# Interleaving the projection of an SSD head group with the scan of the group before it

## What was changed

`xc` and `z_tok` get two buffers each, and the scratch area TMP is laid over the small buffers of the scan to make room. The projection is cut into four pieces, each with one 128-channel piece and the gate of one chunk. The pieces of group 0 stand ahead of the loop. Piece c of group g+1 is issued in the scan of group g, between the front of chunk c+1 and the back of chunk c. The bodies of `front` and `back` are as before.

```diff
-        xc = self.scr(A(4096), (128, 4, 512), BF16)
-        z_tok = self.scr(A(2048), (128, 4, 256), BF16)
+        xcs = [self.scr(A(4096), (128, 4, 512), BF16) for _ in range(2)]
+        z_toks = [self.scr(A(2048), (128, 4, 256), BF16) for _ in range(2)]
...
+        TMP = o[0]
         Mb = [self.scr(A(1024), (128, 4, 128), BF16) for _ in range(2)]
...
-        TMP = A(8192)
+        o[0] = max(o[0], TMP + 8192)
...
-            for g in range(8):
...
+            def proj_piece(g, q):
+                xc, z_tok = xcs[g % 2], z_toks[g % 2]
+                if q == 0:
+                    s_, slotA = self.slot()
+                    wA_ = slotA[:, 0:4096].rearrange("p (a b) -> p a b", a=8)
+                    P.dma("pool", wA_[:, :, 0:256], wv(2048 + g * 256, 256), "ring%d" % s_)
+                    P.dma("pool", wA_[:, :, 256:384], wv(4096 + g * 128, 128), "ring%d" % s_)
+                    P.dma("pool", wA_[:, :, 384:512], wv(5120 + g * 128, 128), "ring%d" % s_)
+                    wts[g] = (wA_, self.wload(wv(g * 256, 256), (128, 8, 256)))
+                wA, wz = wts[g]
+                qq = [2 * g, 2 * g + 1, 16 + g, 24 + g][q]
+                ps = self.acc()
+                for kc in range(8):
+                    self.mm(ps[:, :], wA[:, kc, q * 128:(q + 1) * 128], hT[:, kc, :], kc == 0, kc == 7)
+                pr = pre[q % 2]
+                ca = cacc[q % 2]
+                self.copy(pr[:, 0:3], HAL[:, qq, :])
+                self.copy(pr[:, 3:515], ps[:, :], eng="act")
+                self.copy(HAL[:, qq, :], pr[:, 512:515])
+                self.act(ca, pr[:, 3:515], AF.Identity, bias=convb[:, qq:qq + 1], scale=convw[:, 96 + qq:97 + qq])
+                for k in range(3):
+                    self.stt(ca, pr[:, k:k + 512], convw[:, k * 32 + qq:k * 32 + qq + 1], ca, ALU.mult, ALU.add)
+                self.act(xc[:, q, :], ca, AF.Silu)
+                c = q
+                ps = self.acc()
+                for kc in range(8):
+                    self.mm(ps[:, 0:256], hT[:, kc, c * 128:(c + 1) * 128], wz[:, kc, :], kc == 0, kc == 7)
+                self.act(z_tok[:, c, :], ps[:, 0:256], AF.Silu)
...
-                if STG >= 5:
-                    front(0)
+            if STG >= 5:
+                for q in range(4):
+                    proj_piece(0, q)
+                for g in range(8):
+                    tokmajor(g)
+                    front(g, 0)
                     for c in range(4):
                         if c < 3:
-                            front(c + 1)
-                        back(c)
+                            front(g, c + 1)
+                        if g < 7:
+                            proj_piece(g + 1, c)
+                        back(g, c)
```

More of the change, by code:

```diff
@@ L666, in mixer_ssd @@
         ssq = self.scr(A(64), (128, 4), F32)
-        TMP = A(8192)
+        o[0] = max(o[0], TMP + 8192)
+        assert o[0] <= self.SCRB, o[0]
         P.dma("sp", ng_bc, d["ssd_norm"].rearrange("a b -> (a b)")[occ * 2048:(occ + 1) * 2048].partition_broadcast(128), "sc0")
@@ L734, in mixer_ssd @@
                 st_()
-            for g in range(8):
[L736 to L758, removed]
-                for c in range(4):
[L760 to L766, removed]
@@ new lines, in mixer_ssd @@
+            v4 = lambda ap: ap.rearrange("p (a b) -> p a b", a=4)
+            wts = {}
+            def proj_piece(g, q):
[26 more added lines that the diff above has]
+                self.act(z_tok[:, c, :], ps[:, 0:256], AF.Silu)
@@ L767, in mixer_ssd, with tokmajor @@
+            def tokmajor(g):
+                xc = xcs[g % 2]
+                for c in range(4):
                     pt = self.pb[4 + c % 2]
@@ L775, in mixer_ssd @@
                     self.tt(xdec[:, c, :].rearrange("p (a b) -> p a b", a=4), xv, bc(wdec[:, c, g * 4:(g + 1) * 4], (128, 4, 64), 2), ALU.mult)
[L776 to L821, removed]
@@ L823, in mixer_ssd, with front @@
-                if STG >= 5:
-                    front(0)
+            def front(g, c):
+                xc = xcs[g % 2]
+                b = c % 2
+                cs = slice(c * 128, (c + 1) * 128)
+                pcb = self.pb[6 + c % 2]
+                self.mm(pcb[:, 0:128], xc[:, 2, cs], xc[:, 3, cs], True, True)
+                r1h = R1[b].rearrange("p a b -> p (a b)").bitcast(BF16).rearrange("p (h a b) -> p h a b", h=2, a=4)
+                self.tt(r1h[:, 0], bc(triB, (128, 4, 128), 1), bc(dhi[:, c, g * 4:(g + 1) * 4], (128, 4, 128), 2), ALU.mult, eng="pool")
+                self.tt(r1h[:, 1], bc(triB, (128, 4, 128), 1), bc(dlo[:, c, g * 4:(g + 1) * 4], (128, 4, 128), 2), ALU.mult, eng="pool")
+                psg = self.acc()
+                self.mm(psg[:, :], onesB, r1h[:, 0].rearrange("p a b -> p (a b)"), True, False)
+                self.mm(psg[:, :], onesB, r1h[:, 1].rearrange("p a b -> p (a b)"), False, False)
+                self.mm(psg[:, :], negI, SLb.rearrange("p a b -> p (a b)"), False, True)
+                for e in range(4):
+                    self.act(dec[b][:, e, :], psg[:, e * 128:(e + 1) * 128], AF.Exp, bias=nacs[:, c, g * 4 + e:g * 4 + e + 1], scale=1.0)
@@ new lines, in back @@
+            def back(g, c):
+                xc, z_tok = xcs[g % 2], z_toks[g % 2]
+                b = c % 2
+                cs = slice(c * 128, (c + 1) * 128)
+                pcb = self.pb[6 + c % 2]
+                self.tt(Mb[b], dec[b], bc(pcb[:, 0:128], (128, 4, 128), 1), ALU.mult)
+                py = self.acc()
+                for e in range(4):
+                    self.mm(py[:, e * 64:(e + 1) * 64], Mb[b][:, e, :], xdt[:, c, e * 64:(e + 1) * 64], True, True)
+                self.mm(py[:, 256:512], xc[:, 3, cs], stB[:, g, :], True, True)
+                pst = self.acc()
+                self.mm(pst[:, 0:256], B_tok[:, c, :], xdec[:, c, :], True, True)
+                self.tt(v4(stF[:, g, :]), v4(stF[:, g, :]), bc(cdec[:, c, g * 4:(g + 1) * 4], (128, 4, 64), 2), ALU.mult)
+                self.tt(stF[:, g, :], stF[:, g, :], pst[:, 0:256], ALU.add)
+                self.copy(stB[:, g, :], stF[:, g, :], eng="act")
+                self.tt(v4(t1[b]), v4(py[:, 256:512]), bc(eacs[:, c, g * 4:(g + 1) * 4], (128, 4, 64), 2), ALU.mult)
+                self.tt(t1[b], t1[b], py[:, 0:256], ALU.add)
+                self.tt(v4(yg[b]), v4(x_tok[:, c, :]), bc(Dh_bc[:, g * 4:(g + 1) * 4], (128, 4, 64), 2), ALU.mult, eng="pool")
+                self.tt(t1[b], t1[b], yg[b], ALU.add)
+                self.tt(yg[b], t1[b], z_tok[:, c, :], ALU.mult)
+                self.tt(t1[b], yg[b], yg[b], ALU.mult)
+                self.red(ssq[:, b:b + 1], t1[b])
+                self.act(ssq[:, 2 + b:3 + b], ssq[:, b:b + 1], AF.Ln, bias=self.epsc, scale=1.0 / 256.0)
+                self.act(ssq[:, 2 + b:3 + b], ssq[:, 2 + b:3 + b], AF.Exp, scale=-0.5)
+                self.stt(ynb[b], yg[b], ssq[:, 2 + b:3 + b], ng_bc[:, g * 256:(g + 1) * 256], ALU.mult, ALU.mult)
+                pt = self.pb[4 + c % 2]
+                ptb = pt[:, 0:256].bitcast(BF16)
+                for j in range(2):
+                    self.tr(ptb[:, j * 128:(j + 1) * 128], ynb[b][:, j * 128:(j + 1) * 128], self.identb)
+                self.copy(ynT[:, 2 * g:2 * g + 2, cs], ptb[:, 0:256].rearrange("p (a b) -> p a b", a=2), eng="act")
```

## What the kernel has to compute

```python
def ssd_mixer(h, w_in, conv_w, conv_b, dt_bias, a_log, d_skip, norm_g, w_out):
    ...
    z, xbc, dt = jnp.split(h @ w_in, [2048, 2048 + 4096], axis=-1)
    xbc = jax.nn.silu(causal_dwconv(xbc, conv_w, conv_b))      # 4 taps
    xs, bm, cm = jnp.split(xbc, [2048, 3072], axis=-1)
    dt = jax.nn.softplus(dt + dt_bias)
    ...
    decay = jnp.exp(jnp.where(tri, seg, -jnp.inf))
    cb = jnp.einsum('bclgn,bcsgn->bclsg', c_c, b_c)
    y_diag = jnp.einsum('bclsg,bclsge,bcsgep->bclgep', cb, decay, xdt)
    chunk_states = jnp.einsum('bclgn,bclge,bclgep->bcgepn', b_c, decay_to_end, xdt)
    # state = state * chunk_decay + chunk_states, chunk after chunk
    y = y_diag + y_off + x_c * d_skip
    y = y * jax.nn.silu(z)
    y = grouped_rms_norm(y, norm_g, 8)
    return y @ w_out
```

## Where the time went without the edit

| | before |
|---|---|
| time, median of 3 | 10669.15 us (10658.0 to 10800.35) |
| time of the profiled execution | 10456.83 us |
| its span, slowest core | 10455.5 us |
| PE / DVE / ACT / POOL busy | 55% / 47% / 35% / 17% |
| ACT table loads | 287, 1283 ns each |
| chain that ended last | PE 38%, DVE 23%, ACT 18%, issue 10%, DMA 10% |
| window 1045 to 1568 us (inside layer 0's SSD): PE, DVE, ACT, POOL busy | 230.63, 278.91, 188.26, 118.88 us of 523 |
| granted PE clock in that window | 0.60 |

### Profiler output for the unedited kernel

How to read it: one execution, slowest core, us unless ns; L and a number is a source line. 1 busy time by engine, 2 the same in 40 slices (tenths; PEclk the granted TensorE clock), 3 DMA queues, 4 the chain that set the end, 5 groups by cost and what they waited for, 6 DMA issues and landing times.

```text
span 10455.5 us, 108836 instructions; the slowest of 8 cores (10427.0 to 10455.5 us)
## 1 busy us (share of the span) xinstructions
PE 5773.9 (55%) x31342; PEld 2706.1 (26%) x31342; DVE 4964.3 (47%) x8640; ACT 3689.3 (35%) x7574; POOL 1750.5 (17%) x1735
## 2 busy tenths in 40 slices
PE   3444444447855588455555555558744444444588
PEld 2221222213321133232223232323311222121234
DVE  2555555553324433354555555453255555555432
ACT  1333333332226632233333333332133333333321
POOL 1212222220000000022212121200122221212100
PEclk8666656658876688666666666678855666565789
DMA  6222322225463254400000000114722322232344
GB/s 103 25 39 25 45 25 36 27 25 73 58 84 49 37 70 59 64 5 5 5 4 5 4 5 4 16 24 57 99 23 28 41 25 39 25 40 29 51 58 76
DMA packets 806050, 395.00 MB, mean 38 GB/s; under 512 B 478040, under 2 KB 801056, under 8 KB 805152
## 3 DMA queue, kind: packets, MB, share of 16 engines
q0 software_dynamic: 797744, 367.79, 28.8%
q1 hardware_dynamic: 7728, 20.26, 0.6%
HBM read 747.38 MB, written 8.39 MB: 72 GB/s over the span
## 4 chain that ended last, share of the span: by engine, by line
PE 38%; DVE 23%; ACT 18%; issue 10%; DMA 10%; DVEq 1%; ACTq 1%; POOL 0%; POOLq 0%; SPq 0%
PE pb L320 34%; ACT SCR L338 17%; DVE SCR L355 9%; DVE SCR L342 8%; DMA ring<-ssd_w_in 5%; PE pb L324 4%; DMA ring<-ada_w 2%; DVE SCR L366 2%; DVE SCR L614 2%; DVE XT L342 1%; ACT L338 1%; DMA ring<-ssd_w_out 1%; DVEq L157 1%; ACTq L157 1%; DVE SCR L362 0%
## 5 line engine op out<-in xcount | busy, mean ns | idle before, releaser
L320 PE MATMUL pb<-SCR,ring 128*128 128x512 bf16 (+1 forms) x13824 | 3431.3, 410 | 452.2 <-ACT SCR L338 273.5
L338 ACT ACTIVATE SCR<-pb 128x512 f32<-128x512 f32 (+7 forms) x3376 | 1441.6, 451 | 3868.7 <-PE pb L320 2858.3
L320 PEld LDWEIGHTS pb<-SCR,ring 128*128 128x128 bf16 (+1 forms) x13824 | 1425.5, 105 | 2369.0 <-issue 1019.2
L342 POOL TENSOR_TENSOR SCR<-SCR 128x512 bf16<-128x512 bf16 (+3 forms) x1152 | 1191.0, 1048 | 4319.7 <-ACT SCR L338 3215.6
L320 PE MATMUL pb<-SCR 128*128 128x64 bf16 (+5 forms) x6576 | 1102.2, 318 | 935.1 <-ACT SCR L338 751.1
L324 PE MATMUL pb<-CB,SCR 128*128 128x128 bf16 x3240 | 531.9, 298 | 1914.0 <-DVE SCR L355 1216.9
L338 ACT ACTIVATE SCR<-SCR 128x512 bf16<-128x512 f32 (+10 forms) x1836 | 1058.3, 582 | 1030.4 <-DVE SCR L362 368.7
L342 DVE TENSOR_TENSOR SCR<-SCR 128x256 f32<-128x256 f32 (+4 forms) x1725 | 941.9, 566 | 476.9 <-ACT SCR L338 368.8
L355 DVE SCALAR_TENSOR_TENSOR SCR<-pb,SCR 128x512 bf16<-128x512 f32 (+4 forms) x1184 | 692.0, 600 | 938.1 <-ACT SCR L338 537.9
L355 DVE SCALAR_TENSOR_TENSOR SCR<-SCR 128x512 f32<-128x512 f32 (+1 forms) x1024 | 781.7, 763 | 445.5 <-ACT SCR L338 392.2
L320 PEld LDWEIGHTS pb<-SCR 128*128 128x128 bf16 (+2 forms) x6576 | 549.4, 124 | 1471.8 <-issue 1434.7
(11 more groups left out here) (49 smaller groups left out, 2306.1 us busy)
## 6 DMA issues: line engine op xcount, KB each, us to landing
ring<-mlp_w POOLq DMA_DIRECT2D x128, 1024.0 KB, 9.7
ring<-ssd_w_in POOLq DMA_DIRECT2D x128, 512.0 KB, 6.1
ring<-ada_w POOLq DMA_DIRECT2D x48, 1024.0 KB, 22.1
ring<-ssd_w_in POOLq DMA_DIRECT2D x128, 256.0 KB, 4.3
ring<-ssd_w_out POOLq DMA_DIRECT2D x32, 1024.0 KB, 18.7
ring<-lru_w_in POOLq DMA_DIRECT2D x16, 1024.0 KB, 13.7
ring<-attn_w_qkv POOLq DMA_DIRECT2D x72, 128.0 KB, 3.5
SCR<-x SPq DMA_DIRECT2D x16, 512.0 KB, 3.6
```

Source lines behind the costliest of these rows:

```text
L320: self.P.op("pe", lambda: nc.tensor.matmul(out, lhsT=lhsT, rhs=rhs, start=start, stop=stop), [lhsT, rhs], [out])
L338: self.P.op("act", lambda: nc.scalar.activation(out=out, in_=in_, func=func, **kw), rd, [out])
L342: self.P.op(eng, lambda: e.tensor_tensor(out=out, in0=in0, in1=in1, op=op), [in0, in1], [out])
```

## Timing with the edit

Slower: a run takes 3.2% more time than it did.

| | before | after |
|---|---|---|
| time, median | 10656.94 us (10 runs, 10461.17 to 10832.86) | 11007.91 us (9 runs, 10842.7 to 11268.6) |
| time of the profiled execution | 10456.83 us | 10853.65 us |
| ACT busy, table loads | 3689.3 us, 287 | 4141.6 us, 623 |
| DVE busy | 4964.3 us | 4837.8 us |
| PE busy | 5773.9 us | 5818.5 us |

The ratio is 1.0324 (95% interval 1.0228 to 1.042): slower. In some executions the cores of one die or both run at a lower granted clock and take longer, so all kernel times from here on, medians excepted, are those of executions, or of cores, without that (10456.83 us before and 10842.7 us after, a difference of 386 us or 3.7%), and from the traces of the last two experiments, which are of such longer executions, only the SSD groups are read.

What follows compares the result with a forecast made beforehand. Latency of small operations across in-order DVE, ACT and PE queues bounds the state-space stages. A pipelined group takes 73 us against 62.7; 56 groups x 10 us add 560 us, giving 11200 us (10850 to 11530 in 8 of 10 cases).

Steps and rivals of the forecast that it cites:

- The direction: Whole kernel: slower by over 2% at chance 0.79, within 2% at 0.12, faster by over 2% at 0.09.
- the main step: Between two chunks: the piece queues behind transposes awaiting the norm multiply, so no overlap; next DVE operation 10 us later.
- the hidden weight transfer: Projection of a head group: the change hides the 3.7 us wait for weights.
- The reload: ACT in each chunk: Silu throws out the Exp and Ln table; its 1.28 us reload stands ahead of Ln.
- The chunk: Pipelined scan: first DVE operation at 10.4 us instead of 0.4 after the norm multiply; some 17.7 us a chunk.
- the piece's way from its first matmul to the taps: Each interleaved piece: first matmul over the copy and bias step to the taps, 5.3 us.
- from the norm multiply to the piece's first matmul: PE in each chunk: transposes and next front come first, 2.6 us until the front's sums are ready.
- 1 that came back: Each chunk: of the 10 us added, about 1 us comes back because PE is then free.
- the estimated 4 us for opening the group: Start of a pipelined group: transposing the new group and two fronts, an estimated 4 us.
- The group before: One head group before the change: 62.7 us, with projection pieces, weight wait and four scan chunks.
- The other side: Rival: PE and ACT slip ahead, hiding pieces behind DVE; chunk 13.5, group 58, kernel 10400 us; faster by over 2%: 0.09.

Runs made afterwards that it cites:

- the last two experiments: Changed kernel with pieces 1 to 3's matmuls, copy and bias step issued one chunk earlier (9906.4 us); the same with only matmuls earlier (10438 to 10457 us).

## Review

### Why the prediction was right, and what was mis-sized

**The direction and the main step were right.** The forecast was 11200 us (10850 to 11530), 560 us more than before; the median came to 11007.91 us, inside the range, but the fastest run, 10842.7 us, lies just under it, and 386 us came where 560 were forecast. The median makes the sizes look closer than they were. The prediction said that the projection would not run beside the scan, because each engine takes its queue in order and PE's queue has the previous chunk's transposes, which wait for the norm multiply on DVE, ahead of the next piece's matmuls. The timeline after shows it: PE idle for 6.55 us until the norm multiply, then transposes, front and only then the piece; DVE idle for 5.14 us until the piece arrives. With the matmuls, the copy out of PSUM and the bias step of three pieces in four issued one chunk earlier (and the two small copies that go with them), and the same work and table loads otherwise, the kernel took 9906.4 us instead of 10842.7, and a group 51.7 us instead of 68.4. With the matmuls alone earlier a group took 61.7 us.

**The main cause of the slowdown,** 386 us or 3.7%, is this serial insertion together with the table reload that it brings. Both were measured. With Copy in place of Silu in both kernels, so that no chunk reloads a table, the interleaved kernel took 10544.51 us and the kernel before 10368.07: 176 us are the order alone. The remaining 210 us are the loads. Per group: 6.8 us, of which 3.0 are the order and 3.8 the loads. The 3.0 are a balance. The kernel before did the four pieces back to back. Its first taps began at 1193.03, and those of the next two pieces follow here, 6.0 and 4.7 us apart, since their matmuls ran under the taps of the piece before:

```profile
1198.99 2.46 DVE L355 SCALAR_TENSOR_TENSOR SCR<-SCR 128x512 f32<-128x512 f32 x3 [0.74 <-ACT SCR L338]
...
1203.67 2.46 DVE L355 SCALAR_TENSOR_TENSOR SCR<-SCR 128x512 f32<-128x512 f32 x3 [0.67 <-ACT SCR L338]
```

The change pays the way from matmul over copy and bias step to the taps anew in each chunk: 8.5 to 9.6 us lie between the norm multiply and the scan's next operation on DVE. That eats more than the hidden weight transfer gives (3.7 us in the group read, about 2 us on average). How much each side of the balance is worth over all groups was not measured apart.

**The reload was right in kind and size.** The forecast put one load of 1.28 us per chunk on the chain, the one ahead of Ln, and put no price on the load for Silu. In the changed kernel the wait ahead of the norm multiply was 2.06 us, and 0.79 without the load; without any loads in the chunks a group took 5.1 us less, four loads of 1.28. With a dummy Silu in each chunk of the kernel before, 512 more loads cost 277 us, 1.08 us for each pair. The Trainium skill (page "ScalarE: Activation LUTs", section "What ACT_TABLE_LOAD costs") gives about 1283 ns for the load and a drain of about 1380 ns, 2.66 us for every switch. The load agrees to the nanosecond; the drain doesn't show here: taking the load off the chain gave 1.27 us and not 2.66, and in the kernel with the early pieces ACT begins a load at 887.35 us, 0.03 us after the bias step that ran from 886.51 for 0.81.

**The chunk was mis-sized.** The forecast had 10.4 us from the norm multiply to the scan's next DVE operation (8.8 in the last chunk, which has no front ahead of it), and 73 us a group. Measured were 9.0, 9.6 and 8.5 us in the second to fourth chunk, and 68.4 us a group. The largest error is the piece's way from its first matmul to the taps, taken as 5.3 us from the first piece of a projection: in the four chunks it was 3.9, 4.4, 4.9 and 5.3 us (in the second 1189.24 to 1193.67). The eight matmuls took 2.18, 2.73, 3.24 and 3.58 us. In the projection read for the forecast the loads of weights stood 0.43 us apart: 512 columns in that time are 1.2 GHz, the lower of the two levels of PE's clock. In the last chunk of the changed kernel they stood so too, in the second chunk the last ones followed faster. The forecast thus took the slow level for all four. PE had been idle for 6.3 to 6.6 us ahead of the transposes in all of these chunks, so the idle time alone doesn't tell them apart. From PE's restart to the piece's first matmul it was 5.4, 1.6, 1.6 and 0.2 us, which sets the first and the last chunk in the order of their matmul times, but not the two between; why those differ stays open. The granted clock of the window from 1045 to 1568 us rose from 0.60 to 0.65. The way makes 2.7 of the 4.6 us by which the group was too long; the rest is in smaller terms, such as 2.2 us instead of 2.6 from the norm multiply to the piece's first matmul, 1.0 to 1.3 us instead of 1 that came back, and the estimated 4 us for opening the group.

**The group before was overstated.** 62.7 us was one group; the mean of all is 61.6. This error worked against the other one: 73 - 62.7 = 10.3 us were forecast where 68.4 - 61.6 = 6.8 were measured, and so 560 us where 386 were.

**The other side didn't come.** The strongest way to a faster kernel was that PE and ACT slip ahead and hide the piece behind DVE's work, with 13.5 us a chunk. As the change issues the work they can't. The version with the early pieces shows what that slip is worth when the program order allows it: 10.7 us from one norm multiply to the next in the chunk read (878.63 to 889.33), and 51.7 us a group where the forecast's rival had 58.

### What to carry to other kernels

On engines that take their queues in order, issuing the next stage's work between the steps of this one doesn't by itself overlap them. Here it paid only where that work was issued so that the engine did it while it would otherwise wait. Look for the last operation of a stage that waits for another engine (here the transposes behind the norm multiply), and put the next piece's producers ahead of it on every queue of its chain, PE and ACT both; PE's part alone gave 6.7 of 16.7 us a group. And before two stages are interleaved on ACT, count the switches between their function sets: here each one that stood behind a wait on the chain cost 1.1 to 1.3 us, while one in ACT's idle time was free.

### What was not expected of the hardware

A table load that ACT does while it would wait anyway costs nothing: of each pair of loads added to a chunk of the kernel before, the first was hidden and the second showed, 277 of 657 us in all. Function switches are therefore to be weighed by where they stand and not by their count.
